# The one-hot tiles of an expert gate table, made on GpSimd

## What was changed

Both one-hot tiles of every batch are made by GpSimd, with one `tensor_scalar` for each token and tile: an equality against a per-partition number, for `hot2` with a multiplication by the gate in the same instruction. The branches on VectorE and ScalarE go, and one semaphore takes the place of three.

```diff
@@ GpSimd @@
             pool.dma_start(sub[:, :, :], A["subkeys"]).then_inc(sub_in, 16)
 
+            pool.wait_ge(p_ev, 1)
+            for b in range(BATCHES):
+                if b >= 2:
+                    pool.wait_ge(g_mm, b - 1)
+                for x in range(BATCH):
+                    y = BATCH * b + x
+                    nc.gpsimd.tensor_scalar(hot1[:, b % 2, x, :], iota[:, :], picks[:, 0, y:y + 1], None, ALU.is_equal)
+                    ins = nc.gpsimd.tensor_scalar(hot2[:, b % 2, x, :], iota[:, :], picks[:, 1, y:y + 1],
+                                                  picks[:, 2, y:y + 1], ALU.is_equal, ALU.mult)
+                ins.then_inc(hot_made, 1)
@@ TensorE @@
             def gate_batch(b):
-                pe.wait_ge(hot_act if scaled_by_act(b) else hot_dve, batch_count(b))
+                pe.wait_ge(hot_made, b + 1)
@@ ScalarE @@
-            def scale_hots(b):
-
-                act.wait_ge(hot_bare, batch_count(b))
-                for x in range(BATCH):
-                    y = BATCH * b + x
-                    ins = nc.scalar.activation(hot2[:, b % 2, x, :], hot2[:, b % 2, x, :], ACT.Copy,
-                                               scale=picks[:, 2, y:y + 1])
-                ins.then_inc(hot_act, 1)
@@
-                if i - 2 in GATES and scaled_by_act(GATES.index(i - 2)):
-                    scale_hots(GATES.index(i - 2))
@@ VectorE @@
-            def hots(b):
-
-
-                if b >= 2:
-                    dve.wait_ge(g_mm, b - 1)
-                t = slice(BATCH * b, BATCH * b + BATCH)
-
-                def ones(j):
-                    return (iota[:, :].unsqueeze(1).to_broadcast([P, BATCH, KEYS]),
-                            picks[:, j, t].unsqueeze(2).to_broadcast([P, BATCH, KEYS]), ALU.is_equal)
-
-                nc.vector.tensor_tensor(hot1[:, b % 2, :, :], *ones(0))
-                if scaled_by_act(b):
-                    nc.vector.tensor_tensor(hot2[:, b % 2, :, :], *ones(1)).then_inc(hot_bare, 1)
-                else:
-                    for x in range(BATCH):
-                        y = BATCH * b + x
-                        ins = nc.vector.tensor_scalar(hot2[:, b % 2, x, :], iota[:, :], picks[:, 1, y:y + 1],
-                                                      picks[:, 2, y:y + 1], ALU.is_equal, ALU.mult)
-                    ins.then_inc(hot_dve, 1)
@@
-                if i == GATES[0]:
-                    dve.wait_ge(p_ev, 1)
-                if i in GATES:
-                    hots(GATES.index(i))
```

More of the change, by code:

```diff
@@ L316, in encoder_block @@
     ge, g_mm, g_ev = (sem(x) for x in ("ge", "g_mm", "g_ev"))
-    hot_dve, hot_act, hot_bare = (sem(x) for x in ("hot_dve", "hot_act", "hot_bare"))
+    hot_made = sem("hot_made")
     vt, cf_done, ch, cl = sem("vt"), sem("cf_done"), sem("ch"), sem("cl")
@@ L373, in ln_bank @@
         return 6 + f
[L375 to L381, removed]
     def fused(x):
```

## The computation

```python
q = (tb @ wq).reshape(PEER_TOKEN_BLOCK, PEER_HEADS, 2, PEER_DKEY // 2)
s = jnp.einsum('thpc,hpnc->thpn', q, subkeys).astype(jnp.float32)
sv, si = lax.top_k(s, K)
cand = sv[:, :, 0, :, None] + sv[:, :, 1, None, :]
cv, ci = lax.top_k(cand.reshape(PEER_TOKEN_BLOCK, PEER_HEADS, K * K), K)
i1 = jnp.take_along_axis(si[:, :, 0], ci // K, axis=-1)
i2 = jnp.take_along_axis(si[:, :, 1], ci % K, axis=-1)
e = i1 * PEER_KEYS + i2
gate = jax.nn.softmax(cv, axis=-1)
act = jax.nn.gelu(jnp.einsum('td,thkd->thk', tb, u_tab[e]), approximate=False)
coef = (gate * act.astype(jnp.float32)).astype(tb.dtype)
return jnp.einsum('thk,thkd->td', coef, v_tab[e])
```

## Where the time went without the edit

| | before |
|---|---|
| time, median of 3 runs | 962.52 us (950.21 to 963.87) |
| profiled execution, span of the slowest core | 969.7 us |
| spans of the eight cores | 952.0 to 969.7 us |
| TensorE busy | 887.4 us (92%) |
| VectorE busy | 704.4 us (73%) |
| ScalarE busy | 575.9 us (59%) |
| GpSimd busy | 20.3 us (2%) |
| mean granted TensorE clock, slowest core | 0.943 |

### Its profile

The page is one execution under the profiler, slowest core; times in us unless marked ns, Lnnn a source line. Parts: engine busy times, 40 slices in busy tenths (PEclk is TensorE's granted clock), DMA queues, the critical chain, the costliest instruction groups (busy, mean ns, idle before and its releaser), DMA issues.

```text
span 969.7 us, 11144 instructions; the slowest of 8 cores (952.0 to 969.7 us)
## 1 busy us (share of the span) xinstructions
PE 887.4 (92%) x3951; PEld 677.6 (70%) x3951; DVE 704.4 (73%) x1139; ACT 575.9 (59%) x934; POOL 20.3 (2%) x41
## 2 busy tenths in 40 slices
PE   2899999999999997999799989899899899999996
PEld 2687786777787764776585447777777577777774
DVE  5875201567678734788769968798887898999997
ACT  3652202444577857755472238788787676777774
POOL 1030000000000002000000000000000000000000
PEclk9888887589999999999899999999999999999999
DMA  8731110323700208459967888788878999999995
GB/s 268 233 88 7 60 27 1 94 102 109 223 17 25 64 1 239 130 184 313 333 232 233 273 284 267 268 263 275 263 262 276 309 342 321 319 329 334 328 329 193
DMA packets 55063, 199.16 MB, mean 205 GB/s; under 512 B 6386, under 2 KB 6546, under 8 KB 54880
## 3 DMA queue, kind: packets, MB, share of 16 engines
q1 hardware_dynamic: 51984, 188.31, 59.0%
q0 software_dynamic: 3024, 10.14, 4.3%
HBM read 197.89 MB, written 0.52 MB: 205 GB/s over the span
## 4 chain that ended last, share of the span: by engine, by line
PE 39%; DMA 26%; DVE 15%; issue 12%; ACT 6%; POOL 1%; SPq 0%; ACTq 0%; POOLq 0%; DVEq 0%
DMA raw<-in_v 12%; DMA raw<-in_u 11%; DVE part L1169 10%; PE ps L473 8%; PE ps L475 8%; PE ps L474 8%; ACT part L845 4%; PE ps L494 4%; PE ps L541 3%; PE ps L605 2%; DMA raw<-in_weights 2%; ACT hot L1108 1%; DMA sub<-in_subkeys 1%; PE ps L523 1%; DMA identity<-in_identity 1%
## 5 line engine op out<-in xcount | busy, mean ns | idle before, releaser
L1169 DVE TENSOR_TENSOR part<-raw,part 128x1024 fp32r<-128x1024 f32 x314 | 377.3, 1221 | 100.1 <-ACT part L845 97.8
L845 ACT ACTIVATE part<-raw 128x1024 fp32r<-128x1024 f32 x314 | 327.6, 1055 | 151.4 <-DMA raw<-in_weights 59.1
L473 PE MATMUL ps<-part,hT 128*128 128x512 f32 (+1 forms) x352 | 149.8, 425 | 4.1 <-DVE part L1169 2.6
L475 PE MATMUL ps<-part,hT 128*128 128x512 f32 (+1 forms) x352 | 146.0, 415 | 0.0
L474 PE MATMUL ps<-part,hT 128*128 128x512 f32 (+1 forms) x352 | 145.9, 415 | 0.0
L473 PE MATMUL ps<-part,c_hi 128*128 128x512 f32 x256 | 103.8, 406 | 11.8 <-DVE c_lo L1598 10.2
L474 PE MATMUL ps<-part,c_hi 128*128 128x512 f32 x256 | 100.0, 391 | 0.0
L475 PE MATMUL ps<-part,c_lo 128*128 128x512 f32 x256 | 100.0, 391 | 0.0
L473 PE MATMUL ps<-part,h1T_hi 128*128 128x512 f32 x228 | 95.2, 417 | 4.1 <-DVE part L1169 3.2
L474 PE MATMUL ps<-part,h1T_hi 128*128 128x512 f32 x228 | 91.1, 400 | 0.0
L475 PE MATMUL ps<-part,h1T_lo 128*128 128x512 f32 x228 | 91.0, 399 | 0.0
(11 more groups left out here) (248 smaller groups left out, 1153.4 us busy)
## 6 DMA issues: line engine op xcount, KB each, us to landing
raw<-in_u SPq DMA_DIRECT2D x128, 512.0 KB, 5.0
raw<-in_v SPq DMA_DIRECT2D x128, 512.0 KB, 7.0
raw<-in_weights SPq DMA_DIRECT2D x96, 512.0 KB, 5.6
xin<-in_x POOLq DMA_DIRECT2D x6, 512.0 KB, 5.3
xin<-in_x SPq DMA_DIRECT2D x2, 512.0 KB, 7.7
qk_bias<-in_qk_bias POOLq DMA_DIRECT2D x2, 512.0 KB, 8.8
tg<-in_gate_bias POOLq DMA_DIRECT2D x4, 256.0 KB, 6.2
sub<-in_subkeys POOLq DMA_DIRECT2D x1, 1024.0 KB, 9.8
```

What stands on the lines that cost most here:

```text
L473: nc.tensor.matmul(dst, w_hi, x_hi, start=first, stop=False)
L475: return nc.tensor.matmul(dst, w_lo, x_hi, start=False, stop=last)
L845: nc.scalar.activation(hi(i), raw(i), ACT.Copy).then_inc(hi_made, 1)
L1169: nc.vector.tensor_tensor(lo(i), raw(i), hi(i).bitcast(F32), ALU.subtract).then_inc(lo_made, 1)
```

## Forecast, written ahead of the run

TensorE bounded the one-hot stretch before; with VectorE and GpSimd excluding each other, a batch takes 3.05 + 2.7 = 5.8 us instead of 4.9, and 32 add about 27 us, less a little: 986 us, range 950 to 1040.

## Measured

The edit cost 8.7% of the run time.

The kernel takes 1042.84 us (median of 4 runs, 1038.95 to 1047.17) against 963.19 us before (950.21 to 968.18): a ratio of 1.0867, with a 95% interval of 1.0813 to 1.0921. It is slower by about 80 us, where the prediction had 23.

A forecast was written before the change was run, and what follows sets the result against it.

The forecast's parts named there:

- the freed time on VectorE and ScalarE: One-hot stretch: about 51 us off VectorE, 34 us off ScalarE; only TensorE's waits, 14.7 us, lie on the path.
- 615 ns an instruction: One-hot stretch: the time each GpSimd instruction may take if a batch is to stay at 4.9 us.
- the mechanism: One-hot stretch: a VectorE instruction with two SBUF inputs contends with a GpSimd instruction that reads SBUF.
- the length of GpSimd's instruction: One-hot tiles on GpSimd: 341 ns each, from VectorE's row of the same shape and operands, 2.7 us a batch.
- The sum for a batch: One-hot stretch: 3.05 us of VectorE subtractions plus 2.7 us of GpSimd, 5.8 us in place of 4.9.
- The slower variant: One-hot stretch: GpSimd's instruction half as long again, 512 ns; 7.1 us a batch and about 1032 us.
- The term that was too large: One-hot stretch: engines exclude each other for VectorE's whole subtractions, 2.5 a batch at 1222 ns, 3.05 us.
- The other side: One-hot stretch: GpSimd runs at 341 ns with nothing in its way, the 14.7 us of waits go; 948 us.

## Afterwards

### Why the prediction was wrong

The prediction said 986 us, with a range of 950 to 1040; measured were 1042.84 us against 963.19 before.

**The main cause.** GpSimd, with all eight instructions a batch, sets the pace of the stretch in which the gate table is made: it is busy for 245.9 of 248 us. Two things make it late. Its instructions are long in themselves, 596 ns for the plain one-hot tile and 792 ns for the scaled one, 5.55 us a batch of four tokens where the other engines need 4.9. And VectorE's subtractions, which make the low part of each chunk from two inputs in SBUF, hold it: GpSimd's instructions then add up to 249 us, or 249 / 32 = 7.8 us a batch. From the first to the last matmul on one-hot tiles the kernel took 155.0 us before and 239.8 after. With the second input of the subtractions read from PSUM and nothing else changed it was 168.8 us, so the holding is the larger part. With the multiplication by the gate left out and the subtractions as they were it was 213.2 us. With both edits it was 147.2 us, and nothing was left of the loss.

**What was right.** That the freed time on VectorE and ScalarE would bring little, since TensorE bounds the stretch: with both edits TensorE was busy for 99.1 of 100 us on core 1 (600 to 700 us), and the stretch was only 8 us shorter than before. That a batch has 4.9 us, or 615 ns an instruction: 597 ns an instruction fitted once nothing held it. And that VectorE's subtraction and GpSimd's instruction would get in each other's way: the mechanism was named and is shown. The Trainium skill's page "SBUF — State Buffer", section "Who interferes with whom", says that a VectorE instruction with two SBUF inputs contends with a GpSimd instruction that reads SBUF; the run with the second input from PSUM agrees, 184 us of GpSimd's time against 249.

**The step that failed: the length of GpSimd's instruction.** The sum for a batch, 3.05 us for the subtractions and 2.7 for GpSimd, took VectorE's 341 ns for the same instruction as the nearest row. Measured were 596 and 792 ns, 694 in the mean and 5.55 us a batch, twice the 2.7. The slower variant that the prediction named, 512 ns and 1032 us, was still too short. VectorE's 341 ns belong to the form with two operations, whose like on GpSimd takes 792, 2.3 times as long. The range had no room for a factor of two in a term without any row of its own, and that term counts 256 times.

**The term that was too large.** That the two engines exclude each other was priced at the whole length of VectorE's subtractions, 3.05 us a batch. The holding added (249 - 178) / 32 = 2.2 us. With 2.5 subtractions to a batch that is 0.9 us each, where one is 1.23 us long: an instruction is held for a part of it only, as the one that took 1.77 us in place of 0.79 beside a single subtraction shows. The error is smaller than the first and of the other sign: 3.05 + 5.55 = 8.6 us a batch would have given 963 + 32 x (8.6 - 4.9) = 1081 us, too much. It also lent the forecast its direction: by an estimate from the measured holding, GpSimd at VectorE's 341 ns would have needed 2.7 + 2.2 = 4.9 us a batch, which fits, and next to nothing would have been lost. That "slower" came true with so short an instruction in the sum is luck in part.

**The other side.** The prediction's way to a faster kernel, GpSimd at 341 ns with nothing in its way and 948 us, failed on both counts. The nearest to it that ran is the kernel with both edits, which leaves out the gates and the right low parts: 936.45 us in one run, where the kernel before had 942.16 to 955.16 on that chip.

### What to carry to other kernels

An idle engine is worth what its longest stretch of work can bear: divide the time between two batches by the instructions in it, and where the engine has no row of this kind, let the range hold at least twice VectorE's time; here it was 2.3 times. A part of the work may then fit where the whole doesn't: the tiles of `hot1` alone took GpSimd 4.5 of 4.9 us a batch and cost nothing, but brought nothing either, since TensorE went on waiting for ScalarE's tiles. Before work goes to GpSimd, count VectorE's instructions with two SBUF inputs in that stretch; here some 80 of them, 1.22 us long, added about 0.9 us each and made 178 us of work into 249. Add this price for each of them, rather than stretching GpSimd's time in proportion: with shorter instructions on GpSimd the added time was 72 us, with half as many of them 67.

### What the runs showed of the hardware

The holding is lopsided. GpSimd's instructions go from 0.596 us up to 2.67, beside two subtractions in a row, and from 0.792 up to 3.63, beside three, while VectorE's subtraction has a median of 1226 ns and a maximum of 1457 beside GpSimd, against 1224 and 1227 before. The subtraction at 614.91 us starts while a GpSimd instruction runs (614.45 to 615.05) and takes its usual 1.23 us. GpSimd is busy without a gap here, so most subtractions must start during one of its instructions, and still the median is what it was. The Trainium skill's page "SBUF — State Buffer", section "SBUF: two separate sides", says that whichever of the two starts first gets the shared ports for the whole instruction, and that the other blocks fully. Of GpSimd the trace agrees: its instruction of 615.03 us ends at 616.80, 0.66 us after the subtraction beside it. Of VectorE it doesn't: its subtraction is lengthened by at most 1457 - 1224 = 233 ns, where the instruction that runs when it starts takes 596 or 792 ns in all, and the measurement decides.

On GpSimd the second operation, which brings a second per-partition operand, takes 792 - 596 = 196 ns more for 128 elements a partition; the runs took both away at once and can't tell which of the two it is.
